# A two-layer decoder kernel: router sums folded into the logits' evacuation, and one column product moved into the attention stage

### What does this kernel compute?

```python
for i in range(DEPTH):                       # 2 layers, x is (1, 256, 1024) float32
    mod = silu(c) @ ada_w[i] + ada_b[i]      # 1024 x 6144, cut into six rows of 1024
    sh_m, sc_m, g_m, sh_f, sc_f, g_f = split(mod, 6)
    h = rmsnorm(x, norm_mix_g[i]) * (1 + sc_m) + sh_m
    y = pool_mixer(h) if i == 0 else moba_attention(h)
    x = x + g_m * y
    h = rmsnorm(x, norm_ffn_g[i]) * (1 + sc_f) + sh_f
    x = x + g_f * hier_moe(h)                # router: 4 + 32 logits; 32 experts, 2 per token
return rmsnorm(x, final_norm_g)
```

### What was edited?

The sums of squares go to rows 64 to 127 of the logits' own bank 6, in two groups of 32 rows (before: four groups in bank 1), and the logits take rows 0 to 63 for every k (before: two groups of 64 rows, even and odd k). One copy by DVE then takes both; ACT's copy into `Ssb` is gone, and `pull` has a 37th column that adds the two rows of sums, so the two products with `quarter` are gone as well. In layer 1 each logits product is followed by its squares product. The columns of slice 15 become a unit of the attention stage, after `turn(4)`, with a copy by ACT and the bias added by DVE between `back(7)` and the third residual add.

```diff
-    " q6 k6 q7 k7 va3 bb vb3".split())}
+    " q6 c15 k6 q7 k7 va3 bb vb3".split())}
...
-    pull = np.concatenate([np.eye(P // 2, NL), np.eye(P // 2, NL)], 0).astype(np.float32)
+    pull = np.zeros((P, NL + 1), np.float32)
+    pull[np.arange(NL), np.arange(NL)] = 1.0
+    pull[(64, 96), NL] = 1.0
...
             def squares(L, k):
 
-                pe.wait_ge(S("sq_ready"), L * KC + max(k, 3) + 1)
-                mm(bank[1][32 * (k % 4):32 * (k % 4) + 32, 0:SEQ], ones[:, 0:32], sqT[:, k, :], k < 4, k >= KC - 4)\
+                pe.wait_ge(S("sq_ready"), L * KC + k + 1)
+                mm(bank[6][64 + 32 * (k % 2):96 + 32 * (k % 2), 0:SEQ], ones[:, 0:32], sqT[:, k, :], k < 2, k >= KC - 2)\
                     .then_inc(S("sums"), 1)
 
             def logits(L, k):
-                return mm(bank[6][64 * (k % 2):64 * (k % 2) + 64, 0:SEQ], rwA[:, k, :], xT[:, k, :], k < 2, k >= KC - 2)
+                return mm(bank[6][0:64, 0:SEQ], rwA[:, k, :], xT[:, k, :], k == 0, k == KC - 1)
 
             def route(L):
 
                 pe.wait_ge(S("L_kept"), L + 1)
-                pe.wait_ge(S("S_kept"), L + 1)
                 pe.wait_ge(S("bb_ready"), 1)
                 for t in range(T):
-                    mm(lg_at(t, NL), Lsb[:, t * P:(t + 1) * P], pull, True, True)
-                    last = mm(lg_at(t, NL + 1)[:, NL:NL + 1], Ssb[:, t * P:(t + 1) * P], quarter, True, True)
+                    last = mm(lg_at(t, NL + 1), Lsb[:, t * P:(t + 1) * P], pull, True, True)
                 last.then_inc(S("lg_full"), 1)
...
-                cols(7 + 8 * L)
+                if L == 0:
+                    cols(7)
...
             turn(4)
+            col_unit(15)
             landed(3, 1)
             head_rows("k", 6, 1)
...
-            def mixed_logits(k0, k1):
-                for k in range(k0, k1):
-                    pe.wait_ge(S("mixed", 1), KC + k + 1)
-                    logits(1, k).then_inc(S("logits"), 1)
-
-            project(0, 6, 8)
-            project(1, 6, 8)
-            mixed_logits(0, 2)
-            project(2, 6, 8)
-            mixed_logits(2, 4)
-            for k in range(4):
+            def sums_and_logits(k):
+                pe.wait_ge(S("mixed", 1), KC + k + 1)
+                logits(1, k).then_inc(S("logits"), 1)
                 squares(1, k)
-            project(3, 6, 8)
-            mixed_logits(4, 8)
-            for k in range(4, KC):
-                squares(1, k)
+
+            for p in range(4):
+                project(p, 6, 8)
+                if p:
+                    sums_and_logits(2 * p - 2)
+                    sums_and_logits(2 * p - 1)
+            sums_and_logits(6)
+            sums_and_logits(7)
             route(1)
...
             def rows_of(L):
-                act.wait_ge(S("sums"), KC * (L + 1))
-                copy(Ssb, bank[1][:, 0:SEQ]).then_inc(S("S_kept"), 1)
                 act.wait_ge(S("lg_full"), L + 1)
...
             def route(L):
                 i = 1 + 2 * L
                 dve.wait_ge(S("logits"), KC * (L + 1))
+                dve.wait_ge(S("sums"), KC * (L + 1))
                 nc.vector.tensor_copy(Lsb, bank[6][:, 0:SEQ]).then_inc(S("L_kept"), 1)
...
-                dve.wait_ge(S("cols_full"), 8 + 4 * L)
-                then(nc.vector.tensor_copy(craw[:, G_F, 2:KC], cols_at(7 + 8 * L)))
-                dve.wait_ge(S("g_kept"), L + 1)
-                column(L, G_F, craw[:, G_F, :])
+                if L == 0:
+                    dve.wait_ge(S("cols_full"), 8)
+                    then(nc.vector.tensor_copy(craw[:, G_F, 2:KC], cols_at(7)))
+                    dve.wait_ge(S("g_kept"), 1)
+                    column(0, G_F, craw[:, G_F, :])
...
             back(7)
+            unit_kept("c15")
+            column(1, G_F, craw[:, G_F, :])
             for k in range(2, KC):
                 add_mixed(1, k)
```

More of the change, by code:

```diff
@@ L123, in program @@
         x_sb = sb("x_sb", [P, T, D])
-        NM = 2 * P + NSLOT + 3 * P + NH + EPG + 1 + NL + P + KC
+        NM = 2 * P + NSLOT + 3 * P + NH + EPG + 1 + NL + 1 + P + KC
         cst = sb("cst", [P, NM])
@@ L130, in program @@
         o += 3 * P + NH + EPG
-        quarter, pull = cst[:, o:o + 1], cst[:, o + 1:o + NL + 1]
-        of_eight = cst[:, o + NL + 1:o + NL + 1 + P].rearrange("p (k r) -> p k r", k=KC)
-        in_eight = cst[:, o + NL + 1 + P:NM]
+        quarter, pull = cst[:, o:o + 1], cst[:, o + 1:o + NL + 2]
+        of_eight = cst[:, o + NL + 2:o + NL + 2 + P].rearrange("p (k r) -> p k r", k=KC)
+        in_eight = cst[:, o + NL + 2 + P:NM]
         ones = sb("ones", [P, P])
@@ L202, in program @@
         ye = sb("ye", [P, 2, D // 2])
-        Ssb = xe[:, 0, :, :].rearrange("p k c -> p (k c)")[:, 0:SEQ]
         prT = [[buf[:, 3 * P * a:3 * P * (a + 1)] for a in range(2)]
@@ L310, in cols_at @@
         def cols_at(a):
-            if a in (7, 15):
+            if a == 7:
                 return bank[4][:, 0:NB]
@@ L1302, in _ @@
             evac_prT(4)
+            take_columns(15)
             take_k(6)
```

### What does the profiler show before the change?

The page is one execution under the profiler, slowest core; times in us unless marked ns, Lnnn a source line. Parts: engine busy times, 40 slices in busy tenths (PEclk is TensorE's granted clock), DMA queues, the critical chain, the costliest instruction groups (busy, mean ns, idle before and its releaser), DMA issues.

```text
span 806.2 us, 12536 instructions
## 1 busy us (share of the span) xinstructions
PE 724.7 (90%) x4568; PEld 433.6 (54%) x4568; DVE 241.7 (30%) x660; ACT 170.2 (21%) x394; POOL 39.0 (5%) x70
## 2 busy tenths in 40 slices
PE   3888699998888999978999999969999888899995
PEld 2564455454445445435888888745555454444542
DVE  0013614221111121153767553262411111111113
ACT  4112441111111111132123232244111111101113
POOL 0000001000000000000000000000100000000000
PEclk9989799999999999997999999979999999999999
DMA  9999959999999999999795755252999999999931
GB/s 343 396 400 375 413 198 388 418 417 418 418 417 416 419 415 415 364 389 331 293 367 210 252 207 211 104 209 82 388 417 417 418 417 419 415 417 418 415 155 54
DMA packets 70446, 274.86 MB, mean 341 GB/s; under 512 B 4480, under 2 KB 17920, under 8 KB 53888
## 3 DMA queue, kind: packets, MB, share of 16 engines
q1 hardware_dynamic: 70400, 274.23, 85.8%
HBM read 273.16 MB, written 1.05 MB: 340 GB/s over the span
## 4 chain that ended last, share of the span: by engine, by line
PE 70%; DMA 21%; DVE 5%; SPq 2%; issue 1%; ACT 1%; DVEq 0%; ACTq 0%
PE bank L452 63%; DMA ring<-in_exp_w_up_dram 16%; DMA ring<-in_ada_w_dram 5%; PE bank L572 3%; PE bank L559 1%; PE bank L682 1%; SPq L335 1%; DVE acc L1348 1%; PE bank L862 1%; DVE ye L1345 1%; DVE keep L1348 0%; SPq L355 0%; SPq L360 0%; DVE keep L1621 0%; DVE reg_a L1348 0%
## 5 line engine op out<-in xcount | busy, mean ns | idle before, releaser
L452 PE MATMUL bank<-ring,xe 128*64 128x256 f32 x1984 | 227.8, 382 | 23.0 <-DMA ring<-in_exp_w_up_dram 19.0
L452 PEld LDWEIGHTS bank<-ring,xe 128*64 128x64 f32 x1984 | 144.2, 137 | 91.1 <-issue 25.2
L452 PE MATMUL bank<-ring,heT 128*64 128x512 f32 x512 | 123.9, 604 | 0.0
L1345 DVE TENSOR_TENSOR reg_c<-reg_c,bank 128x128 f32<-128x128 f32 x64 | 18.4, 288 | 295.4 <-ACT reg_c L1065 295.4
L426 POOL COPY xe<-reg_a 128x512 f32 x62 | 38.1, 614 | 728.0 <-PE bank L452 385.2
L1065 ACT ACTIVATE reg_c<-bank 128x128 f32<-128x128 f32 x64 | 17.7, 277 | 258.1 <-PE bank L452 255.6
L1002 ACT ACTIVATE ye<-bank 128x512 f32<-128x512 f32 (+1 forms) x72 | 41.7, 585 | 139.2 <-PE bank L452 139.1
L452 PE MATMUL bank<-reg_b,ring 128*128 128x256 f32 x256 | 60.0, 389 | 1.7 <-ACT reg_b L1209 1.7
L1345 DVE TENSOR_TENSOR reg_b<-bank,colp 128x512 f32 x64 | 44.3, 692 | 44.7 <-issue 37.5
L452 PEld LDWEIGHTS bank<-ring,heT 128*64 128x64 f32 x512 | 31.2, 136 | 47.2 <-issue 46.9
L452 PEld LDWEIGHTS bank<-reg_b,ring 128*128 128x128 f32 x256 | 48.9, 195 | 8.7 <-issue 2.2
(11 more groups left out here) (167 smaller groups left out, 542.8 us busy)
## 6 DMA issues: line engine op xcount, KB each, us to landing
ring<-in_exp_w_gate_dram SPq DMA_DIRECT2D x64, 1024.0 KB, 15.8
ring<-in_exp_w_up_dram SPq DMA_DIRECT2D x64, 1024.0 KB, 17.7
ring<-in_exp_w_down_dram SPq DMA_DIRECT2D x64, 1024.0 KB, 14.6
ring<-in_ada_w_dram SPq DMA_DIRECT2D x16, 1536.0 KB, 11.1
ring<-in_ada_w_dram SPq DMA_DIRECT2D x32, 768.0 KB, 12.5
ring<-in_w_qkv_dram SPq DMA_DIRECT2D x12, 1024.0 KB, 11.3
ring<-in_w_o_dram SPq DMA_DIRECT2D x4, 768.0 KB, 8.3
x_sb<-in_x_dram SPq DMA_DIRECT2D x1, 1024.0 KB, 5.4
```

The costliest lines, as they stand in the source:

```text
L452: return nc.tensor.matmul(o_, l_, r_, start=start, stop=stop)
L1345: return nc.vector.tensor_tensor(o_, a_, b_, op)
```

### How long did it take before?

| | us |
|---|---|
| median of 3 runs (807.95, 808.02, 811.2) | 808.02 |
| the profiled execution's own time | 807.95 |
| its span | 806.2 |
| PE busy | 724.7 (90%) |
| PE weight loads, beside PE | 433.6 (54%) |
| DVE busy | 241.7 (30%) |
| ScalarE (ACT) busy | 170.2 (21%) |
| chain that ended last: PE / DMA / DVE | 70% / 21% / 5% |

### What was predicted before the run?

The prediction took PE, busy without a gap in layer 1's attention, and the routing steps up to the gather as setting the end. 1.4 + 0.5 - 0.6 + 0.2 = +1.5 us gave 809.5 us, range 807.0 to 811.4.

### Faster or slower?

Run time went up by 1.4%.

The changed kernel takes 819.54 us (818.45 to 821.99) where the kernel before takes 807.99 us: a ratio of 1.0139, with an interval of 1.0111 to 1.0166, or 9.0 to 13.4 us. The two profiled executions lie a little further apart, 807.95 and 821.83 us, spans 806.2 and 820.1 us. In layer 0's routing the two traces are up to 1.8 us apart, at `turn(4)` of layer 1's attention 0.1 us, so the difference from there on can be read off place by place. (`turn(4)`, six transposing products, is the unit ahead of the new one; `k6`, eight products, is the unit behind it, and `weigh(4)` follows `k6`.)

A forecast was written before the change was run, and what follows sets the result against it.

The forecast's parts named there:

- The unit of slice 15: Layer 1's attention: slice 15's column products enter PE's path and cost what such a unit took before, 1.40 us: +1.4 us.
- The clock: Ahead of the gather: PE idles longer without the column products, so the clock may rise later; 0 to +1.3 us, taken +0.2.
- The router products: Layer 1, ahead of the last projection: logits and squares paired, 0.9 to 1.1 us a pair, +0.5 us.
- The steps taken away: Layer 1, behind the last projection: ACT's copy of the sums and two products of 0.36 us, partly overlapped, go: -0.6 us.
- In layer 0 the logits: Even and odd k one after another on the same rows: 1.5 us more, none at the end, hidden by slice 7's weight wait.
- DVE's extra bias add: Layer 1's attention: the added bias step on DVE fits into DVE's idle time; no term in the sum.
- The column products taken out of the routing stage: Layer 1: they leave a place where PE had time, as the gather waited 2.21 us for DVE's pick; nothing won.
- what delays the gather delays the end: Routing stages: a delay of the gather delays the release of the ring's buffers and so the kernel's end.

### Why was the prediction wrong?

A time of 809.5 us was forecast, 1.5 us more than before and no change by the half per cent. It is 819.54 us, 1.4% slower. The direction of the sum was right, its size was not: the terms for the unit and for the router products failed, by some 8 and 4.5 us.

**The unit of slice 15 (forecast +1.4 us, measured +9.3 us): the main cause.** The columns of slice 15 became a unit of twelve thin instructions in the attention stage. The prediction priced this unit by its sister of slice 14, 1.40 us, and took for granted that its operand is ready: the wait was put at nothing. But the operand is not ready. The unit stands behind `turn(4)`, which PE leaves at 466.8 us, and DVE finishes the sums of slice 15 at 471.2 us; the timeline of the kernel before already showed both. PE waits 4.42 us, and behind the wait the granted clock falls to 0.53 and 0.61: the unit takes 2.42 us, and `k6`, the unit of eight products that follows, takes 5.88 us instead of 3.54 us. With the unit alone moved, and nothing else changed, the kernel before became 0.93% slower (0.63 to 1.23%) with the same 4.42 us of wait. With the unit one stage later, behind `turn(5)`, where the sums are ready, the changed kernel's ratio to the kernel before fell from 1.0139 to 1.0067 and the unit cost 1.3 us.

**The clock (forecast +0.2 us out of 0 to 1.3, at the gather).** The prediction looked for the clock's price in the routing stage, where PE idles longer without the column products: 4.71 us ahead of the gather instead of 2.21 us. There it cost nothing in the changed kernel (the gather took 15.56 us to the first expert's products, 15.69 us before) and at most 1.1 us in the other runs. It was paid in the attention, some 3.4 us (1.0 in the unit, 2.3 in `k6`), behind a wait that the prediction did not see. With the sums made ready earlier, so that PE waited only 1.85 us, the clock still fell, though later, and `k6` took 5.39 us.

The Trainium skill, "TensorE: Matmul & The Clock Gate", section "What's actually happening", says that the default state of the clock is the throttled one and that activity releases it. The trace agrees as far as it goes: the granted clock is 0.53 right behind a wait of 4.42 us and 1.00 again when `k6` is done.

**The router products (forecast +0.5 us, all of it ahead of the last projection; measured 5.0 us, 2.8 ahead of it and 2.3 behind).** The prediction gave two logits products and two squares products together 0.9 to 1.1 us, which holds only if the two kinds, on different rows, overlap. They did not: with 64-row logits and 32-row squares in turn every product ran alone, 0.56 us each, 2.25 us for the four. For the eight products behind the last projection the prediction had no term of cost at all. With the squares made 64 rows wide as well, logits and squares ran side by side, and the stretch from the first logits to the products with `pull` took 8.64 us instead of 13.51 us (8.47 us before), and the changed kernel's ratio fell to 1.0069. So this loss came from the change of shape between neighbours, not from the logits' shared rows.

The Trainium skill, "TensorEngine Tiling (Array Packing)", section "Key Properties", has this rule: changing the tiling mode, and not just the tile, drains TensorE. The traces agree: 0.56 us from product to product when the shape alternates, and starts of logits and squares 0.01 us apart when it does not.

**The steps taken away (forecast -0.6 us, measured -0.4 us).** From the products with `pull` to ACT's square root it took 0.67 us instead of 1.06 us, so 0.4 us came from the products with `quarter`. The copy by ACT that went won almost nothing: DVE's copy now waits for the last squares, as ACT's did, and PE was idle between them and the products with `pull` for 0.59 us instead of 0.63 us. This is the whole gain of the change, under a loss of 14 us between the two profiled executions.

**What held.** In layer 0 the logits took 5.35 us instead of 1.95 us, 3.4 us more where 1.5 us was forecast, as part of them ran at a low clock (0.50 from 80 to 82 us, where the kernel before had 1.00). It still cost nothing: the two waits for the weights of slice 7 shrank from 1.49 and 2.37 us to none and 1.01 us, and from the first logits to the second half of slice 7 it was 11.07 us, against 11.06 us before. (The squares of layer 0, for which the prediction had no term, took 1.90 us instead of 1.05 us on two groups of rows instead of four; the wait for slice 6 behind them shrank from 1.51 to 0.73 us.) DVE's extra bias add took 0.16 us in idle time. The column products taken out of the routing stage won nothing, as the gather waits for DVE's pick in both kernels. And what delays the gather delays the end one for one: 14.06 us at the first expert, 13.9 us at the end.

With both causes mended, the unit one stage later and all products 64 rows wide, the ratio to the kernel before was 1.0024 (0.9987 to 1.0061). Within this interval the two causes account for the loss.

### What carries over to other kernels?

Before work is moved to an engine that runs in program order, look up when its operand is ready and when the engine will be at that place; a unit that costs 1.3 us where its input is ready cost 9.3 us one stage earlier. A wait on TensorE is to be priced with the slow products behind it, here 4.4 us and 3.4 us. Small products that were to run side by side did so here only in one shape: with the squares widened from 32 to 64 rows the stretch was 0.2 us longer than before, and with the two shapes in turn 5 us.

### What was not expected of the hardware?

The granted clock fell after a wait of 1.85 us, when twelve one-column instructions (1.3 us) followed it; the same twelve without a wait left it at 1.00. Products of 64 and of 32 rows in turn, on disjoint rows of one bank, ran one after another (0.56 us from start to start, every one a group of its own).
